# W_down's first visit: POOL subtracts the second halves of six of the seven operands, VectorE the rest

## The chip, the cores and the metric

The kernel runs on one core of a Trainium2 chip. The metric is the device time of one launch in microseconds (us), the median of the runs. Engines are named as in the profile: PE is TensorE, DVE is VectorE, ACT is ScalarE, POOL is GpSimd, SP issues most DMAs. SBUF is the on-chip memory, PSUM the memory that matmuls write.

## What is computed

One step of a decoder layer over 544 tokens (512 of a prompt, 32 of eight samples): RMSNorm, forgetting attention, output projection, and a feed-forward part with a squared ReLU. The change lies in the last product, `@ w_down`, in float32:

```python
def sq_relu_mlp(x, g, w_up, w_down):
    h = rms_norm(x, g) @ w_up
    return jnp.square(jax.nn.relu(h)) @ w_down
...
    hp = hp + sq_relu_mlp(hp, mlp_norm[i], w_up[i], w_down[i])
    hs = hs + sq_relu_mlp(hs, mlp_norm[i], w_up[i], w_down[i])
```

D_MODEL is 2048 and D_FF 8192. The tokens are handled in two halves of 272 (`HALF`).

## The kernel before

**Two parts of a number.** A float32 value x is split into hi, x rounded to the format of the fast matmul (float32r), and lo = x - hi. A product is three matmuls: w_hi by lo, w_hi by hi, w_lo by hi (L2474 to L2476). ScalarE makes each hi by a cast, VectorE each lo by a subtraction with two inputs in SBUF. This holds for weights (`w_hi`, `w_lo`, made by L1897 `rest_down`) and for operands (`d_fac`, from the raw values `d_raw`).

**Seven products.** W_up and W_down are multiplied by a scheme of the Strassen kind: 2 x 2 blocks, seven products in place of eight, with sums of weight blocks (`s_sum`, `s_diff`: L1907, L1916, L1921, L1926) and sums of operands. W_down is worked off in 32 visits (`NV`), each of seven products, n = 0 to 6, in the order D1, D7, D6, D2, D5, D4, D3. A product is two halves (h = 0, 1) of four chunks of 128 rows, so 2 x 4 x 3 matmuls with 272 columns. Halves of weights (128x512 values) go through four places; a cast of one waits until the half three before it has been used (`a_used`).

**The seven operands.** They are rows that W_up's blocks have written to HBM (`u_rows`, stored by POOL's queue, L865 to L872). In the first visit (v = 0) the whole of each operand is loaded (`load_operand`, L638, 1088 KB each), cast by ScalarE in two halves of 128x1088 (`operand_cast`, L1201) and subtracted by VectorE in two halves (`operand_rest`, L1883). Operand 0 is made before the visit, the others (n = 1 to 6) in it. From the second visit on one new row pair of each operand is brought in per visit (`pair_cast` L1207, `pair_rest` L1890).

**What sets the order.** The order on each engine is written out by hand; semaphores join the engines. VectorE counts its operand halves in `u_lo_made`, TensorE waits before each half product for the weights' `a_lo` and, in the first visit, for `u_lo_made` (L2467). VectorE's program around the first visit is a list: operand remainder, weight remainders, a sum of weights, and so on (L1983 to L2015). POOL's program ends with a loop over W_up's 32 blocks that stores each block's rows (L874); the stores of the last block (q = 31) wait for squares that ScalarE makes in the second visit. POOL computes nothing in the two W phases but eight subtractions near the beginning of W_up (L860) and the sum of squares before it (L796).

Of the kernel before, what the change touches and what calls it, by code (L numbers as in the profile page):

```python
# [9 lines left out]
ALU = mybir.AluOpType  # L10
# [6 lines left out]
def fox_layer(nc, x_prompt, x_sample, cache_k, cache_v, cache_logf, page_table, attn_norm, w_qkv, q_norm,  # L17
              k_norm, w_fgate, b_fgate, w_o, mlp_norm, w_up, w_down,
              y_prompt, y_sample, nk_prompt, nv_prompt, nf_prompt, nk_sample, nv_sample, nf_sample):
    _, SEQ, D = x_prompt.shape  # L20
    NB, DS, _ = x_sample.shape
    _, NPOOL, PAGE, NKV, HD = cache_k.shape
    NH = cache_logf.shape[3]
    NPG = page_table.shape[1]
# [24 lines left out]
    with ExitStack() as ctx:  # L49
        def sem(name):  # L50
            return ctx.enter_context(nc.semaphore(name))
# [5 lines left out]
        def at(name, shape, dt, offset=None):  # L57
            n = 4
            for s in shape[1:]:
                n *= s  # L60
            if offset is None:
                offset = top[0]
                top[0] += -(-n // 64) * 64
            return nc.alloc_sbuf_tensor_at(name, shape, dt, offset=offset), offset, offset + n

        def operand(name, offset):
            hi, _, e = at(name + "_hi", [P, UC, HALF], F32R, offset)
            return hi, at(name + "_lo", [P, UC, HALF], F32R, e)[0]
# [76 lines left out]
        d_raw = [at("d_raw0", [P, 3, 2, UC, HALF], F32, kq_at)[0], at("d_raw1", [P, 4, 2, UC, HALF], F32, act_at)[0]]  # L145
        d_fac = [at("d_fac0", [P, 3, 2, UC, HALF], F32R, kq_at)[0], at("d_fac1", [P, 4, 2, UC, HALF], F32R, act_at)[0]]
# [160 lines left out]
        cdiag_made = sem("cdiag_made")  # L307
# [56 lines left out]
        a_t = sem("a_t")  # L364
        u_stored = [sem(f"u_stored{i}") for i in range(7)]
        u_loaded, U_BASE = page_loaded[0:7], 16 * NB
        u_hi_made = sem("u_hi_made")
        u_lo_made = sem("u_lo_made")
        pair_loaded = [sem("pair_loaded0"), sem("pair_loaded1")]
# [9 lines left out]
        NQ = DFF // (2 * P)  # L379
# [9 lines left out]
        def w_half(w, r):  # L389
            return w[:, r // 2, (r % 2) * 4:(r % 2) * 4 + 4]  # L390
# [16 lines left out]
        U_T1, U_N4, U_B21, U_B22, U_B11, U_T2, U_T3 = range(7)  # L407
        PART = [U_B11, U_T3, U_T2, U_B21, U_T1, U_N4, U_B22]
        OPS = [slice(U_B11, U_T3 + 1), slice(U_T1, U_B22 + 1)]

        def part_of(tensors, part):
            return tensors[0][:, part - U_B11] if part >= U_B11 else tensors[1][:, part]
# [3 lines left out]
        def down_sum(n):  # L416

            return {D1: w_raw[:, A11], D2: w_raw[:, A12], D4: w_raw[:, A22], D6: s_diff, D3: s_diff}.get(n, s_sum)

        def down_part(n, h):  # L420
            return down_sum(n)[:, 4 * h:4 * h + 4, :]

        def down_bank(v, b):
            return ps[:, 3 * (v % 2) + b, 0:HALF]
# [304 lines left out]
        def _(pool):  # L729
# [133 lines left out]
            def store_row(q, i, part):  # L863
                pool.wait_ge(a_sq, 4 * q + i + 1)
                pool.dma_start(u_rows[q, :, part, :], t_buf[:, i]).then_inc(u_stored[part], 16)  # L865

            def store_sums(q):
                pool.wait_ge(a_t, 4 * q + 4)
                pool.dma_start(u_rows[q, :, U_T1, :], t1_row).then_inc(u_stored[U_T1], 16)
                pool.dma_start(u_rows[q, :, U_T2, :], t2_row).then_inc(u_stored[U_T2], 16)  # L870
                pool.dma_start(u_rows[q, :, U_T3, :], t_buf[:, C12]).then_inc(u_stored[U_T3], 16)
                pool.dma_start(u_rows[q, :, U_N4, :], n4_row[:]).then_inc(u_stored[U_N4], 16)  # L872

            for q in range(NQ):  # L874
                store_row(q, C11, U_B11)
                store_row(q, C22, U_B22)
                store_row(q, C21, U_B21)
                store_sums(q)


        @block.scalar
        def _(act):
# [326 lines left out]
            def cast_down(v, n, h):  # L1209

                g = QH * v + 2 * n + h
                if g < 4:
                    act.wait_ge(a_used, QH * NQ + g - 3)
                else:
                    act.wait_ge(a_used, A_END + g - 3)
                if n == D1:
                    act.wait_ge(quad_loaded[A11], down_arrived(v))
                elif n == D7:
                    act.wait_ge(a_sum, down_sums(v, 1))
                elif n == D6:  # L1220
                    act.wait_ge(a_sum, down_sums(v, 2))
                elif n == D2:
                    act.wait_ge(quad_loaded[A12], down_arrived(v))
                elif n == D5:
                    act.wait_ge(a_sum, down_sums(v, 3))
                elif n == D4:
                    act.wait_ge(quad_loaded[A22], down_arrived(v))
                else:
                    act.wait_ge(a_sum, down_sums(v, 4))
                nc.scalar.copy(w_half(w_hi, g % 4), down_part(n, h)).then_inc(a_hi, 1)  # L1230
# [134 lines left out]
        def _(dve):  # L1365
# [513 lines left out]
            def operand_rest(n, h):  # L1879

                dve.wait_ge(u_hi_made, 2 * n + h + 1)
                fac, raw, half = part_of(d_fac, PART[n]), part_of(d_raw, PART[n]), slice(4 * h, 4 * h + 4)
                nc.vector.tensor_tensor(fac[:, 1, half, :], raw[:, 1, half, :], fac[:, 0, half, :], ALU.subtract  # L1883
                                        ).then_inc(u_lo_made, 1)
# [8 lines left out]
            def rest_down(v, n, hs=(0, 1)):  # L1893
                for h in hs:
                    g = QH * v + 2 * n + h
                    dve.wait_ge(a_hi, A_END + g + 1)
                    nc.vector.tensor_tensor(w_half(w_lo, g % 4), down_part(n, h), w_half(w_hi, g % 4), ALU.subtract  # L1897
                                            ).then_inc(a_lo, 1)
# [89 lines left out]
            down_s3(0)  # L1988
            rest_down(0, D1, (1,))
            operand_rest(1, 0)  # L1990
            operand_rest(1, 1)
            rest_down(0, D7)
            down_s2(0)
            operand_rest(2, 0)
            operand_rest(2, 1)
            rest_down(0, D6)
            for i in (C12, C22, C21):
                add(NQ - 1, i)
            operand_rest(3, 0)
            operand_rest(3, 1)  # L2000
            rest_down(0, D2)
            down_s1(0)
            operand_rest(4, 0)
            operand_rest(4, 1)
            rest_down(0, D5)
            take_a(0)
            operand_rest(5, 0)
            operand_rest(5, 1)
            rest_down(0, D4)
            down_s4(0)  # L2010
            operand_rest(6, 0)
            operand_rest(6, 1)
            rest_down(0, D3)
            pair_rest(1, 0)
            down_s3(1)  # L2015
# [32 lines left out]
        def _(pe):  # L2048
# [411 lines left out]
            def down_product(v, n, bank, start):  # L2460

                fac, out = part_of(d_fac, PART[n]), down_bank(v, bank)
                for h in range(2):
                    g = QH * v + 2 * n + h
                    pe.wait_ge(a_lo, A_END + g + 1)
                    if v == 0:
                        pe.wait_ge(u_lo_made, 2 * n + h + 1)  # L2467
                    wh, wl = w_half(w_hi, g % 4), w_half(w_lo, g % 4)
                    for c in range(4 * h, 4 * h + 4):
                        r = (v + c) % UC  # L2470
                        if v and c == UC - 1:
                            pe.wait_ge(u_lo_made, 14 + 2 * (v - 1) + (PART[n] <= U_B22) + 1)
                        hi, lo = fac[:, 0, r, :], fac[:, 1, r, :]
                        pe.matmul(out, wh[:, c % 4], lo, start=start and c == 0, stop=False, skip_group_check=not start)  # L2474
                        pe.matmul(out, wh[:, c % 4], hi, start=False, stop=False, skip_group_check=not start)  # L2475
                        ins = pe.matmul(out, wl[:, c % 4], hi, start=False, stop=c == UC - 1, skip_group_check=not start)  # L2476
                    ins.then_inc(a_used, 1)
# [57 lines left out]
```

## Time and profile before

| | us |
|---|---|
| median of 3 runs | 2136.52 |
| lowest, highest | 2135.17, 2137.2 |
| the profiled execution | 2138.7 |
| its span | 2136.4 |

The profile is one execution. Its times start at the span's start. The first visit of W_down lies from about 1424 to 1453 us. "Idle before" in brackets is the time in which an engine did nothing before an instruction, with what released it; a group written as x2 has the time of both. An instruction's time has some 0.08 us of overlap with the next one's.

### The profile page before, as it was taken

What the parts mean: (1) busy time and instruction counts of PE and PEld (TensorE: products, weight loads), DVE (VectorE), ACT (ScalarE), POOL (GpSimd) and SP (SyncE); (2) the same over time, 40 slices, a digit from 0 to 9 for tenths busy, and PEclk for the clock granted to TensorE, in tenths of its full rate; (3) what the DMA queues carried; (4) which work ended last, traced back from release to release, by engine and by line L of the source; (5) the groups of instructions that cost most, each with busy time, mean ns of one, the idle gap of its engine ahead of it and who ended that gap; (6) DMA issues with size and microseconds to landing.
All of it is one profiled execution on the core that took longest, in us unless ns stands there. A gap on an engine that the chain in (4) does not pass through costs nothing.

```text
span 2136.4 us, 43197 instructions
## 1 busy us (share of the span) xinstructions
PE 2085.1 (98%) x16686; PEld 2021.4 (95%) x16686; DVE 1582.2 (74%) x2531; ACT 1030.9 (48%) x1959; POOL 307.4 (14%) x473
## 2 busy tenths in 40 slices
PE   8999999998999999999999999999999999999999
PEld 6999997676999989999999999989999999999999
DVE  6766654555433698888888888899878888887876
ACT  5433324555432455555555555565545454554554
POOL 2410002444111231111111111110000000000000
PEclk9999999999999999999999999999999999999999
DMA  5333235883222245455555545485454555454553
GB/s 167 89 90 89 79 104 184 264 251 117 71 83 87 60 117 157 137 151 142 146 144 144 151 137 156 132 276 165 138 152 137 146 144 143 137 144 136 167 169 107
DMA packets 436567, 299.58 MB, mean 140 GB/s; under 512 B 17586, under 2 KB 407444, under 8 KB 436420
## 3 DMA queue, kind: packets, MB, share of 16 engines
q1 hardware_dynamic: 423284, 265.41, 44.2%
q0 software_dynamic: 13088, 32.26, 4.5%
q8 instruction: 84, 1.38, 0.3%
q14 instruction: 63, 0.52, 0.1%
q10 hardware_dynamic: 48, 0.02, 0.0%
HBM read 259.16 MB, written 38.47 MB: 139 GB/s over the span
## 4 chain that ended last, share of the span: by engine, by line
PE 80%; DVE 7%; DMA 5%; issue 3%; ACT 3%; SPq 2%; POOL 0%; ACTq 0%; DVEq 0%
PE ps L2412 10%; PE ps L2415 10%; PE ps L2414 10%; PE ps L2474 8%; PE ps L2077 7%; PE ps L2476 7%; PE ps L2475 7%; PE ps L2078 7%; PE ps L2081 7%; DMA d_raw<-u_rows 4%; DVE w_lo L1897 1%; PE ps L2253 1%; DVE s_sum L1921 1%; PE ps L2278 1%; PE ps L2307 1%
## 5 line engine op out<-in xcount | busy, mean ns | idle before, releaser
L2474 PE MATMUL ps<-d_fac,w_hi 128*128 128x272 f32 x1792 | 523.6, 292 | 12.6 <-DVE w_lo L1897 7.5
L2476 PE MATMUL ps<-d_fac,w_lo 128*128 128x272 f32 x1792 | 518.2, 289 | 0.0
L2475 PE MATMUL ps<-d_fac,w_hi 128*128 128x272 f32 x1792 | 516.4, 288 | 0.0
L2474 PEld LDWEIGHTS ps<-d_fac,w_hi 128*128 128x128 f32 x1792 | 337.2, 188 | 19.2 <-issue 15.3
L2077 PE MATMUL ps<-act_lo,w_hi 128*128 128x272 f32 x1280 | 351.5, 292 | 1.3 <-DVE act_lo L1647 1.3
L2078 PE MATMUL ps<-act_hi,w_hi 128*128 128x272 f32 x1280 | 346.7, 289 | 0.0
L2475 PEld LDWEIGHTS ps<-d_fac,w_hi 128*128 128x128 f32 x1792 | 337.7, 188 | 0.0
L2476 PEld LDWEIGHTS ps<-d_fac,w_lo 128*128 128x128 f32 x1792 | 337.1, 188 | 0.0
L2081 PE MATMUL ps<-act_hi,w_lo 128*128 128x272 f32 x1280 | 266.2, 289 | 0.0
L2077 PEld LDWEIGHTS ps<-act_lo,w_hi 128*128 128x128 f32 x1280 | 242.2, 189 | 4.6 <-issue 3.1
L2078 PEld LDWEIGHTS ps<-act_hi,w_hi 128*128 128x128 f32 x1280 | 242.1, 189 | 0.0
L2412 PE MATMUL ps<-t_lo,w_hi 128*128 128x272 f32 x768 | 223.6, 291 | 4.6 <-issue 2.3
L2412 PE MATMUL ps<-b_lo,w_hi 128*128 128x272 f32 x768 | 223.3, 291 | 2.3 <-issue 2.0
L1369 DVE TENSOR_TENSOR w_lo<-w_raw,w_hi 128x1024 fp32r<-128x1024 f32 x80 | 98.0, 1224 | 168.8 <-ACT w_hi L888 168.7
L2415 PE MATMUL ps<-t_hi,w_lo 128*128 128x272 f32 x768 | 222.9, 290 | 0.0
L2415 PE MATMUL ps<-b_hi,w_lo 128*128 128x272 f32 x768 | 222.8, 290 | 0.0
L2414 PE MATMUL ps<-t_hi,w_hi 128*128 128x272 f32 x768 | 221.7, 289 | 0.0
L2414 PE MATMUL ps<-b_hi,w_hi 128*128 128x272 f32 x768 | 221.7, 289 | 0.0
L2081 PEld LDWEIGHTS ps<-act_hi,w_lo 128*128 128x128 f32 x1280 | 201.0, 189 | 0.0
L888 ACT CAST w_hi<-w_raw 128x1024 fp32r<-128x1024 f32 x80 | 83.7, 1046 | 237.6 <-PE ps L2081 237.6
L1129 ACT CAST w_hi<-s_sum 128x512 fp32r<-128x512 f32 x192 | 116.0, 621 | 140.5 <-PE ps L2415 73.2
L1129 ACT CAST w_hi<-w_raw 128x512 fp32r<-128x512 f32 x192 | 119.1, 622 | 109.4 <-PE ps L2415 107.7
(286 smaller groups left out, 4419.6 us busy)
## 6 DMA issues: line engine op xcount, KB each, us to landing
w_raw<-in_w_up SPq DMA_DIRECT2D x128, 512.0 KB, 6.4
w_raw<-in_w_down SPq DMA_DIRECT2D x100, 512.0 KB, 5.0
w_raw<-in_w_qkv SPq DMA_DIRECT2D x48, 512.0 KB, 3.8
u_rows<-t_buf POOLq DMA_DIRECT2D x128, 136.0 KB, 2.1
d_raw<-u_rows SPq DMA_DIRECT2D x31, 544.0 KB, 4.0
w_raw<-in_w_o SPq DMA_DIRECT2D x32, 512.0 KB, 4.0
v_page<-in_cache_v SPq DMA_DIRECT2D x64, 256.0 KB, 5.4
d_raw<-u_rows SPq DMA_DIRECT2D x31, 408.0 KB, 5.7
```

What stands on the lines that cost most here:

```text
L888: nc.scalar.copy(w_hi[:, k % 2], w_raw[:, k % 4]).then_inc(w_hi_made, 1)
L1129: nc.scalar.copy(w_half(w_hi, (QH * q + n) % 4), factor(n)).then_inc(a_hi, 1)
L1369: nc.vector.tensor_tensor(w_lo[:, k % 2], w_raw[:, k % 4], w_hi[:, k % 2], ALU.subtract).then_inc(w_lo_made, 1)
L2077: pe.matmul(out[:, a, :], wh, l[:, cols], start=start, stop=False)
L2078: pe.matmul(out[:, a, :], wh, h[:, cols], start=False, stop=False)
L2081: ins = pe.matmul(out[:, a, :], wl, h[:, cols], start=False, stop=stop)
L2412: pe.matmul(out, wh[:, c % 4], lo[:, c], start=start and c == 0, stop=False, skip_group_check=not start)
L2414: pe.matmul(out, wh[:, c % 4], hi[:, c], start=False, stop=False, skip_group_check=not start)
L2415: ins = pe.matmul(out, wl[:, c % 4], hi[:, c], start=False, stop=c == UC - 1, skip_group_check=not start)
L2474: pe.matmul(out, wh[:, c % 4], lo, start=start and c == 0, stop=False, skip_group_check=not start)
L2475: pe.matmul(out, wh[:, c % 4], hi, start=False, stop=False, skip_group_check=not start)
L2476: ins = pe.matmul(out, wl[:, c % 4], hi, start=False, stop=c == UC - 1, skip_group_check=not start)
```

## The change

POOL makes the second half (h = 1) of the operand remainders n = 1 to 6. VectorE keeps their first halves, both halves of operand 0, and all of the weights. POOL counts its six in `u_lo_pool`, a semaphore that served POOL in the attention part (`cdiag_made`) and stands at 16 (`NH`) by then; TensorE waits for that one at h = 1 of these products. `lo_by_dve` is the count of VectorE's own halves, used in the later visits too. POOL's six stand in its program behind the stores of block 30 and ahead of those of block 31.

```diff
+        u_lo_pool, U_LO_BASE = cdiag_made, NH
...
+        POOL_RESTS = range(1, 7)
+
+        def lo_by_dve(n, h):
+            return 2 * n + h + 1 - sum(2 * k + 1 <= 2 * n + h for k in POOL_RESTS)
...
-            for q in range(NQ):
+            def store_all(q):
                 store_row(q, C11, U_B11)
                 store_row(q, C22, U_B22)
                 store_row(q, C21, U_B21)
                 store_sums(q)
+
+            def operand_rest(n):
+
+                pool.wait_ge(u_hi_made, 2 * n + 2)
+                fac, raw, half = part_of(d_fac, PART[n]), part_of(d_raw, PART[n]), slice(4, 8)
+                nc.gpsimd.tensor_tensor(fac[:, 1, half, :], raw[:, 1, half, :], fac[:, 0, half, :], ALU.subtract
+                                        ).then_inc(u_lo_pool, 1)
+
+            for q in range(NQ - 1):
+                store_all(q)
+            for n in POOL_RESTS:
+                operand_rest(n)
+            store_all(NQ - 1)
...
             operand_rest(1, 0)
-            operand_rest(1, 1)
             rest_down(0, D7)
             down_s2(0)
             operand_rest(2, 0)
-            operand_rest(2, 1)
...
-                    if v == 0:
-                        pe.wait_ge(u_lo_made, 2 * n + h + 1)
+                    if v == 0 and h == 1 and n in POOL_RESTS:
+                        pe.wait_ge(u_lo_pool, U_LO_BASE + n)
+                    elif v == 0:
+                        pe.wait_ge(u_lo_made, lo_by_dve(n, h))
```

VectorE at the second and third product of the first visit, before (operands in `d_raw`/`d_fac`, weights in `w_raw`, `s_sum`, `s_diff`, `w_lo`):

```order
L1883 TENSOR_TENSOR d_fac_118<-d_raw_116,d_fac_118 128x1088 x2
L1897 TENSOR_TENSOR w_lo<-s_sum,w_hi 128x512 x2
L1916 TENSOR_TENSOR s_diff<-s_sum,w_raw 128x1024
L1883 TENSOR_TENSOR d_fac_118<-d_raw_116,d_fac_118 128x1088 x2
L1897 TENSOR_TENSOR w_lo<-s_diff,w_hi 128x512 x2
L1792 TENSOR_TENSOR t_buf<-ps,c_buf 128x272
```

The same place in the changed kernel (its lines are numbered some 19 higher here):

```order
L1902 TENSOR_TENSOR d_fac_118<-d_raw_116,d_fac_118 128x1088
L1916 TENSOR_TENSOR w_lo<-s_sum,w_hi 128x512 x2
L1935 TENSOR_TENSOR s_diff<-s_sum,w_raw 128x1024
L1902 TENSOR_TENSOR d_fac_118<-d_raw_116,d_fac_118 128x1088
L1916 TENSOR_TENSOR w_lo<-s_diff,w_hi 128x512 x2
L1811 TENSOR_TENSOR t_buf<-ps,c_buf 128x272
```

One of each pair of operand remainders is gone; the rest of the order is the same.

POOL's last instructions in the changed kernel, from the sums of block 30 on; `u_rows` are the stored rows:

```order
L875 DMA u_rows<-tmp_c 128x272
L876 DMA u_rows<-tmp_c 128x272
L877 DMA u_rows<-t_buf 128x272
L878 DMA u_rows<-n_row 128x272
L890 TENSOR_TENSOR d_fac_118<-d_raw_116,d_fac_118 128x1088 x2
L890 TENSOR_TENSOR d_fac_119<-d_raw_117,d_fac_119 128x1088 x4
L871 DMA u_rows<-t_buf 128x272 x3
```

The six subtractions stand between the stores of two blocks; before, the stores followed one another.

## Rows read from the trace of the kernel before

**Rows 1.** The page: busy time of each engine in the whole span.

```profile
PE 2085.1 (98%) x16686; PEld 2021.4 (95%) x16686; DVE 1582.2 (74%) x2531; ACT 1030.9 (48%) x1959; POOL 307.4 (14%) x473
```

**Rows 2.** Busy times in 1415-1450: length, PE, PEld, DVE, ACT, POOL; clock; DMA.

```profile
1415.00:1450.00 35.00, 28.20 (x216) 27.16 (x214) 34.54 (x43) 26.93 (x41) 2.14 (x4) 1.00 0.91 281
```

**Rows 3.** Timeline of PE: visit's start, and matmuls after idle time (start, us, idle).

```profile
1423.89 0.29 PE L2474 MATMUL ps<-d_fac,w_hi 128*128 128x272 f32 x1
...
1431.62 0.36 PE L2474 MATMUL ps<-d_fac,w_hi 128*128 128x272 f32 x1 [1.50 <-issue]
...
1436.75 0.39 PE L2474 MATMUL ps<-d_fac,w_hi 128*128 128x272 f32 x1 [1.88 <-DVE w_lo L1897]
...
1441.54 0.36 PE L2474 MATMUL ps<-d_fac,w_hi 128*128 128x272 f32 x1 [1.51 <-issue]
...
1445.45 0.39 PE L2474 MATMUL ps<-d_fac,w_hi 128*128 128x272 f32 x1 [0.65 <-DVE w_lo L1897]
...
1450.24 0.36 PE L2474 MATMUL ps<-d_fac,w_hi 128*128 128x272 f32 x1 [1.51 <-issue]
```

**Rows 4.** Timeline of DVE in the first visit.

```profile
1423.68 2.49 DVE L1883 TENSOR_TENSOR d_fac<-d_raw,d_fac 128x1088 fp32r<-128x1088 f32 x2
1426.09 1.29 DVE L1897 TENSOR_TENSOR w_lo<-s_sum,w_hi 128x512 fp32r<-128x512 f32 x2
...
1433.60 2.49 DVE L1883 TENSOR_TENSOR d_fac<-d_raw,d_fac 128x1088 fp32r<-128x1088 f32 x2 [0.43 <-ACT d_fac L1201]
1436.01 1.29 DVE L1897 TENSOR_TENSOR w_lo<-w_raw,w_hi 128x512 fp32r<-128x512 f32 x2
```

**Rows 5.** Timeline of ACT: casts of operands 1 to 4, both halves together.

```profile
1421.59 2.10 ACT L1201 CAST d_fac<-d_raw 128x1088 fp32r<-128x1088 f32 x2
...
1425.14 2.11 ACT L1201 CAST d_fac<-d_raw 128x1088 fp32r<-128x1088 f32 x2
...
1432.46 2.10 ACT L1201 CAST d_fac<-d_raw 128x1088 fp32r<-128x1088 f32 x2 [2.44 <-DMA d_raw<-u_rows]
...
1435.79 2.11 ACT L1201 CAST d_fac<-d_raw 128x1088 fp32r<-128x1088 f32 x2
```

**Rows 6.** Chain of waits, 1421.5 to 1437: the load of operand 3.

```profile
1421.97 10.47 DMA d_raw<-u_rows
```

**Rows 7.** POOL's and DVE's timelines at 580; durations (min/median/max ns) of three lines.

```profile
579.91 1.35 POOL L796 TENSOR_TENSOR tmp_c<-tmp_c,tmp_b 128x544 f32<-128x544 f32 x1 [9.92 <-ACT tmp_b L1065]
...
580.28 1.28 DVE L1703 SCALAR_TENSOR_TENSOR b_lo<-xT,gains,b_hi 128x272 fp32r<-128x272 f32 x1 [0.66 <-ACT b_hi L1074]
...
L1703 DVE SCALAR_TENSOR_TENSOR b_lo<-xT,gains,b_hi x7: 1283/1291/1296, 580.3 to 732.5; 128x272 fp32r<-128x272 f32 x7
...
L1714 DVE SCALAR_TENSOR_TENSOR b_lo<-xT,gains,b_hi x7: 501/502/505, 567.7 to 725.4; 128x272 fp32r<-128x272 f32 x7
...
L860 POOL TENSOR_TENSOR t_lo<-t_raw,t_hi x8: 762/1203/2686, 749.6 to 763.8; 128x272 fp32r<-128x272 f32 x8
```

**Rows 8.** Timelines of DVE and POOL between 740 and 765.

```profile
740.29 0.45 DVE L1724 TENSOR_TENSOR t_lo<-t_raw,t_hi 128x272 fp32r<-128x272 f32 x1 [1.06 <-ACT t_hi L1094]
...
756.94 2.69 POOL L860 TENSOR_TENSOR t_lo<-t_raw,t_hi 128x272 fp32r<-128x272 f32 x1 [5.50 <-ACT t_hi L1107]
...
759.27 2.08 DVE L1757 TENSOR_TENSOR w_lo<-s_diff,w_hi 128x512 fp32r<-128x512 f32 x2
...
759.58 5.46 POOL L860 TENSOR_TENSOR t_lo<-t_raw,t_hi 128x272 fp32r<-128x272 f32 x5
```

**Rows 9.** PE after idle time, and two windows: the granted clock stands third from last.

```profile
741.85 0.36 PE L2412 MATMUL ps<-t_lo,w_hi 128*128 128x272 f32 x1 [2.31 <-issue]
...
740.00:744.00 4.00, 2.15 (x14) 2.18 (x15) 3.31 (x7) 3.07 (x8) 4.00 (x4) 0.91 0.00 0
744.00:748.00 4.00, 4.00 (x20) 3.80 (x20) 4.00 (x7) 3.01 (x8) 4.00 (x3) 0.67 0.02 4
```

**Rows 10.** Timeline of POOL: the stores of W_up's last block.

```profile
1466.28 1.71 POOL L865 DMA_DIRECT2D u_rows<-t_buf  x3 [47.60 <-ACT t_buf L1143]
```

More of the change, by code:

```diff
@@ L1999, in _ @@
             operand_rest(3, 0)
-            operand_rest(3, 1)
             rest_down(0, D2)
@@ L2003, in _ @@
             operand_rest(4, 0)
-            operand_rest(4, 1)
             rest_down(0, D5)
@@ L2007, in _ @@
             operand_rest(5, 0)
-            operand_rest(5, 1)
             rest_down(0, D4)
@@ L2011, in _ @@
             operand_rest(6, 0)
-            operand_rest(6, 1)
             rest_down(0, D3)
@@ L2471, in down_product @@
                         if v and c == UC - 1:
-                            pe.wait_ge(u_lo_made, 14 + 2 * (v - 1) + (PART[n] <= U_B22) + 1)
+                            pe.wait_ge(u_lo_made, lo_by_dve(6, 1) + 2 * (v - 1) + (PART[n] <= U_B22) + 1)
                         hi, lo = fac[:, 0, r, :], fac[:, 1, r, :]
```

## The prediction

> **What bounds the kernel now.** I read the busy times first: TensorE is busy for 98% of the span [rows 1], so what the change can be worth is what TensorE waits for in the place that is changed. The change touches only the first visit of W_down. The busy times of the stretch 1415 to 1450 us show what is special there: VectorE is busy 34.54 of 35 us and TensorE only 28.20 [rows 2]. VectorE is the bound of this visit. TensorE's timeline has the price. The visit begins at 1423.89, and before five of its later products TensorE idles 1.50, 1.88, 1.51, 0.65 and 1.51 us [rows 3], 7.05 us in all. Those waits end at the weight remainders (w_lo, L1897) that VectorE makes behind the operand remainders (d_fac, L1883). VectorE's timeline shows the queue: two L1883 from 1423.68, then two L1897 from 1426.09, so one L1883 costs the queue (1426.09 - 1423.68)/2 = 1.20 us and one L1897 0.60; before the fourth product two L1883 from 1433.60, two L1897 from 1436.01 [rows 4], and TensorE starts at 1436.75.
>
> A second limit stands behind VectorE: the load of the fourth operand runs 10.47 us, from 1421.97 [rows 6], and ScalarE's cast of it can start only at 1432.46 [rows 5]. Nothing in the change moves that load.
>
> **What the change removes.** Six L1883 leave VectorE, 6 x 1.20 = 7.2 us of a queue that hardly idles. Were that all, the fourth product could start 1.20 us earlier (its first weight remainder is then made behind one L1883 after 1433.60, not two): 1435.55. From there the products run nearly back to back: 0.6 us of wait is left before the fifth, because ScalarE casts the fifth operand until 1435.79 + 2.10 = 1437.9 [rows 5] and the fifth's weights behind it; then the products end the visit at 1448.3. (A product is 24 matmuls, 3.03 us; with the tail of its last one it fills the 3.26 us from 1441.54 to 1445.45 - 0.65 [rows 3].) Before, it ended 3.03 us after 1450.24, at 1453.27. The gain would be 5.0 us, not 7.2, since the load bounds it.
>
> **What it adds.** Six tensor_tensor of 128x1088 on POOL. POOL has none of that size in the trace. Its 272 columns take 0.76 us at the least and its 544 columns 1.35 [rows 7], so a column costs (1.35 - 0.76)/272 = 2.2 ns, and 1088 columns take 0.76 + 816 x 0.0022 = 2.56 us. POOL is free for it: it stands in the queue behind the stores of the second last block of W_up, and those of the last come only at 1466.28 [rows 10], so that the six now stand ahead of them costs nothing. Each result is due one half product (1.51 us) after the first half starts, and POOL starts when ScalarE has cast the second half (n = 1: 1421.59 + 2.10 = 1423.69; n = 2: 1425.14 + 2.11 = 1427.25; n = 3: 1432.46 + 2.10 = 1434.56 [rows 5]). With POOL undisturbed that is in time: 1434.56 + 2.56 = 1437.1, due at 1435.55 + 1.51 = 1437.06. New waits on POOL's semaphore would cost some tenths.
>
> **But the two engines don't run side by side.** While POOL added 544 columns (from 579.91, 1.35 us), VectorE's scalar_tensor_tensor of 272 columns, issued at 580.28, took 1.28 us; the same work on the same shape without POOL beside it takes 0.50 [rows 7]. It ended at 581.56, so it ran from 581.06: it stood still for 0.78 us, until 0.2 us before POOL's end. Seven of seven such pairs show 1.28 to 1.30 us [rows 7]. Around 760 it is mutual: POOL's five operations of 272 columns from 759.58 take 5.46 us, not 5 x 0.76, and VectorE's pair of L1757 from 759.27 takes 2.08 us [rows 8], not the 1.29 of its like [rows 4]. They take turns, whole instruction by whole instruction. Both of VectorE's inputs come from SBUF in all of these, and the same holds for nearly all that it does in the first visit.
>
> So each moved remainder takes 1.20 us off VectorE's queue and puts a standstill in its place. POOL's operation becomes ready while VectorE runs one of its own (the queue is full), gets its turn at the end of that, and VectorE's next instruction stands until 0.2 us before POOL is done: 2.56 - 0.2 = 2.35 us. The bounds: nothing, if no instruction of VectorE with two SBUF inputs is due then (one such, at 740.29, took its normal 0.45 us beside a tensor_scalar of POOL [rows 8], so one operand on POOL may not block; the new operations have two); and the full 2.56 us. I take 2.35, as the 544-column pairs are nearest in kind. The net price is 2.35 - 1.20 = 1.15 us each, 6.9 us for six.
>
> Walked through: VectorE ends its remaining L1883 of n = 1 at 1423.68 + 1.20 = 1424.88 [rows 4]. POOL's, ready since 1423.75, takes its turn until 1427.46. The weights of the second product, due next, are made at 1427.3 to 1427.98, not from 1426.09, and TensorE starts on them at 1428.1: 1.2 us late (before: no wait). POOL's n = 2 is ready by then, takes the next turn until 1430.5, and the second half of these weights comes out at 1431.0, 1.5 us after TensorE wants it. The sum of the third product, its casts, one L1883 (1.20) and its weights follow: it starts at 1434.05, not 1431.62. ScalarE's cast of the fourth operand slips with it to 1435.65; POOL's turn then runs from 1436.8 to 1439.3, the weights are made behind it, and the fourth product starts at 1439.95, not 1436.75. In the same way the fifth starts at 1445.9 (before 1441.54), the sixth at 1451.1 (1445.45) and the seventh at 1457.0 (1450.24). The lateness grows as 1.2, 2.4, 3.2, 4.4, 5.6, 6.8 us, a little over a microsecond for each operation of POOL. The load is no limit any more. The visits behind are as before: VectorE and TensorE are shifted alike, and a TensorE that is busy all the time gives nothing back. I forecast +6.8 us.
>
> The Trainium skill says the same of the mechanism (SBUF — State Buffer, section Who interferes with whom): an instruction of VectorE with two SBUF inputs contends with one of GpSimd that reads SBUF, and whichever starts first holds the shared ports for its whole length. The trace agrees, with the 1.28 us in place of 0.50. A reader who moves work by counting busy time alone gets the gain of 5.0 us; with the page's rule he gets a loss.
>
> **The clock** could add to it. After TensorE idled 2.31 us (to 741.85) its granted clock fell from 2.4 to 1.2 GHz: means of 0.91 and 0.67 over two stretches of 4 us [rows 9] are (0.09 + 0.33) x 4/0.5 = 3.3 us at the half. In the first visit the waits of 1.88 us and less left it at 1.00 [rows 2, 3]. In the walk two waits are longer than that (before the fourth product, 2.9, and before the sixth, 2.15). A fall costs at most half of 3.3 us, but both stand before long waits that take up most of it, so I put nothing in the forecast and 2 x 1.65 = 3.3 us in its upper end.
>
> **The time.** The profiled execution took 2138.7 us with a span of 2136.4; the median of the runs is 2136.52. The difference is one of the visit alone, so I add it to the median: 2136.5 + 6.8 = 2143.3 us.
>
> **Rivals.**
> A, no blocking at this size, or only where it doesn't matter: the mechanism of the removed 1.20 us, with the load of the fourth operand as the limit, 5.0 us faster, 2131.5. It decides the case if VectorE's next instruction runs at its normal duration beside POOL's. Against it: seven of seven pairs. 0.10.
> B, partial blocking: VectorE gets in between parts of a long operation of POOL, or half of the standstills meet a time when it waits anyway (before 1433.60 it waited 0.43 us for ScalarE). The point of balance is 1.20 us per operation; three blocked in place of six give 3 x 2.35 - 6 x 1.20 = -0.15 us, about 2136.4; four or five give up to +4.2. 0.18.
> C, POOL starves: it doesn't get its turn between instructions of VectorE that stand ready. One row is for it: POOL's subtraction of 272 columns at 756.94 took 2.69 us [rows 8], far more than the one instruction of VectorE that it should wait for. Then TensorE waits for POOL at the second halves: in the second product until VectorE's next read of PSUM, at about 1429.7, plus 2.56 us, so 1432.3 in place of 1428.4, and less in the later ones, where VectorE waits for casts. I price it at +5 (of +4 to +8), 2141.5; slower too. 0.12.
> The forecast, taking turns: 0.60.
>
> **How the numbers follow.** What a measurement of this kernel can tell from no change is about 0.2%, 4.3 us: faster is under 2132.2, slower over 2140.8. Slower: the forecast and C but for the share that stays under 4.3 us (the forecast with VectorE's waits hiding two standstills): 0.72. Same: 0.18. Faster: 0.10. The range goes from the balance point of B, 2136.0, to 6 x (2.56 - 1.20) = 8.2 plus the clock's 3.3, 2148.0; it leaves out A and the lower edge of B.
>
> **What would show it.** In the changed kernel's profile six tensor_tensor on POOL of about 2.6 us, up to 3.8 with their wait; beside them VectorE instructions of 128x512 at some 2.9 to 3.0 us, not 0.68; the products' starts later by the steps above; VectorE still busy through the visit, which ends near 1460 and not 1453.3. Were these VectorE instructions at 0.68 us and the fourth product at 1435.6, rival A is right. Were POOL's operations at 4 us and more with waits of TensorE for POOL, C is. The forecast is wrong if POOL's operation takes much less than 2.56 us, or if the blocked instruction is released at POOL's first part.

## The result, and the profile after

The changed kernel takes 2142.07 us, the median of 9 runs (2139.61 to 2143.97); the kernel before took 2135.48 us beside it (9 runs, 2133.83 to 2137.53). The ratio is 1.0027, its 95% interval 1.0018 to 1.0035: slower by 6.6 us, where 6.8 were forecast. The profiled execution has a span of 2142.2 us, 5.8 more than that of before.

POOL's timeline in the first visit (start, us, engine, line; L890 is the moved subtraction):

```profile
1424.52 8.23 POOL L890 TENSOR_TENSOR d_fac<-d_raw,d_fac 128x1088 fp32r<-128x1088 f32 x2 [5.11 <-ACT d_fac L1220]
1435.85 2.53 POOL L890 TENSOR_TENSOR d_fac<-d_raw,d_fac 128x1088 fp32r<-128x1088 f32 x1 [3.11 <-ACT d_fac L1220]
1439.18 2.70 POOL L890 TENSOR_TENSOR d_fac<-d_raw,d_fac 128x1088 fp32r<-128x1088 f32 x1 [0.80 <-ACT d_fac L1220]
1447.76 2.74 POOL L890 TENSOR_TENSOR d_fac<-d_raw,d_fac 128x1088 fp32r<-128x1088 f32 x1 [5.88 <-ACT d_fac L1220]
1450.80 2.62 POOL L890 TENSOR_TENSOR d_fac<-d_raw,d_fac 128x1088 fp32r<-128x1088 f32 x1 [0.30 <-ACT d_fac L1220]
```

The shortest is 2.53 us, where 2.56 were worked out. VectorE's timeline in the same time, the answer to [rows 4] (L1902 was L1883, L1916 was L1897, L1935 was L1916):

```profile
1425.62 1.28 DVE L1916 TENSOR_TENSOR w_lo<-s_sum,w_hi 128x512 fp32r<-128x512 f32 x2
1427.59 2.80 DVE L1935 TENSOR_TENSOR s_diff<-s_sum,w_raw 128x1024 f32<-128x1024 f32 x1 [0.68 <-DVE w_lo L1916]
1430.31 3.58 DVE L1902 TENSOR_TENSOR d_fac<-d_raw,d_fac 128x1088 fp32r<-128x1088 f32 x1
...
1436.07 3.46 DVE L1902 TENSOR_TENSOR d_fac<-d_raw,d_fac 128x1088 fp32r<-128x1088 f32 x1
1439.46 3.57 DVE L1916 TENSOR_TENSOR w_lo<-w_raw,w_hi 128x512 fp32r<-128x512 f32 x2
1442.95 1.21 DVE L1940 TENSOR_TENSOR s_sum<-w_raw 128x1024 f32<-128x1024 f32 x1
...
1448.23 5.74 DVE L1916 TENSOR_TENSOR w_lo<-w_raw,w_hi 128x512 fp32r<-128x512 f32 x2
```

Each of these instructions has a normal duration elsewhere: 1.28 us for L1902, 1.28 for a pair of L1916, 1.22 for 1024 columns. What is above that is standstill: 1.58 + 2.30 + 2.18 + 2.29 + 4.46 = 12.8 us for six operations of POOL, 2.1 each. The last pair stood twice. Off against it are the six instructions taken away, 7.2 us, which leaves 5.6 us.

VectorE's idle times make up the rest. Before L1935 it idled 0.68 us, where it had not before. The row puts this down to a w_lo of its own, but the chain of waits shows a load, and L1935 does wait for a block of W_down (start, us):

```profile
1415.90 10.41 DMA w_raw<-in_w_down
...
1426.92 0.67 issue
```

That block landed at 1427.51; in the kernel before, whose VectorE came to this sum one L1883 later, it had landed half a microsecond before it was needed (1426.76 against 1427.29). With another 0.10 us of idle time, and the 0.43 us of [rows 4] gone, the queue is 12.8 - 7.2 + 0.68 + 0.10 - 0.43 = 6.0 us longer.

TensorE's timeline, the answer to [rows 3], with the visit's start and the middle of the second product:

```profile
1424.63 0.29 PE L2489 MATMUL ps<-d_fac,w_hi 128*128 128x272 f32 x1
...
1429.04 0.29 PE L2491 MATMUL ps<-d_fac,w_lo 128*128 128x272 f32 x1
1429.45 0.36 PE L2489 MATMUL ps<-d_fac,w_hi 128*128 128x272 f32 x1
...
1434.60 0.57 PE L2489 MATMUL ps<-d_fac,w_hi 128*128 128x272 f32 x1 [3.41 <-DVE w_lo L1916]
1442.48 0.40 PE L2489 MATMUL ps<-d_fac,w_hi 128*128 128x272 f32 x1 [2.11 <-DVE w_lo L1916]
1446.07 0.36 PE L2489 MATMUL ps<-d_fac,w_hi 128*128 128x272 f32 x1 [0.30 <-issue]
1451.11 0.39 PE L2489 MATMUL ps<-d_fac,w_hi 128*128 128x272 f32 x1 [1.78 <-DVE w_lo L1916]
1454.03 0.39 PE L2489 MATMUL ps<-d_fac,w_hi 128*128 128x272 f32 x1 [1.15 <-DVE w_lo L1916]
1457.01 0.36 PE L2489 MATMUL ps<-d_fac,w_hi 128*128 128x272 f32 x1 [1.21 <-DVE w_lo L1916]
```

TensorE's long waits still end at VectorE's `w_lo`. Once it waited for POOL: matmuls follow one another at 0.13 us here, but the second half of the second product began at 1429.45, 0.28 us late, just behind the end of POOL's first subtraction (1424.52 + 4.79 = 1429.31). To compare kernels I count from the first matmul of the visit (1423.89 before, 1424.63 after), since the executions reach it some tenths apart. The third product starts at +9.97 us (before +7.73), the fourth at +17.85 (+12.86), the fifth at +21.44 (+17.65), the sixth at +26.48 (+21.56), the seventh at +32.38 (+26.35), and the second visit at +35.69 (+29.66): 6.03 us late. The third visit starts at +59.04 (+52.13), 6.91 late: another 0.9 us is lost in the second visit.

TensorE's clock fell in the visit, which it did not before:

```profile
1430.00:1435.00 5.00, 1.59 (x12) 1.41 (x11) 5.00 (x4) 2.75 (x5) 2.74 (x1) 0.89 1.11 374
1435.00:1440.00 5.00, 5.00 (x24) 5.00 (x23) 5.00 (x6) 4.10 (x6) 3.35 (x2) 0.50 1.12 364
1440.00:1445.00 5.00, 2.89 (x22) 2.57 (x22) 5.00 (x4) 0.74 (x2) 1.88 (x1) 0.93 0.32 89
```

(Length, PE, PEld, DVE, ACT, POOL, then the granted clock, DMA share, GB/s.) After the idle 3.41 us it is at 1.2 GHz, and the third product takes 5.8 us in place of 3.3, both with the tail of the last matmul. It hid: the weights of the fourth product came only at 1442.4, behind two standstills, 2.1 us after the slow product had ended.

### The profile page after: what moved, and what is told of

The parts are those of the page before. It is cut to its first block, busy times and chain, and to the rows that moved or that the text cites. A ratio compares the mean times of both kernels' runs of the same rounds, so it can differ in the third digit from the quotient of the medians.

```text
span 2142.2 us, 43197 instructions
## 1 busy us (share of the span) xinstructions
PE 2086.0 (97%) x16686; PEld 2021.3 (94%) x16686; DVE 1588.2 (74%) x2525; ACT 1031.1 (48%) x1959; POOL 324.5 (15%) x479
## 4 chain that ended last, share of the span: by engine, by line
PE 80%; DVE 7%; DMA 5%; issue 3%; ACT 3%; SPq 2%; POOL 0%; DVEq 0%; ACTq 0%
PE ps L2425 10%; PE ps L2428 10%; PE ps L2427 10%; PE ps L2489 8%; PE ps L2491 7%; PE ps L2490 7%; PE ps L2090 7%; PE ps L2091 7%; PE ps L2094 7%; DMA d_raw<-u_rows 3%; DVE w_lo L1916 2%; PE ps L2266 1%; PE ps L2291 1%; DMA w_raw<-in_w_down 1%; DVE d_fac L1909 1%
```

## The experiments

Seven kernels, each timed beside the kernel before. "Late" is the start of the second visit against the first matmul of the first, less the 29.66 us of before.

| kernel | POOL's part | late, us | time - time before, us | ratio, 95% |
|---|---|---|---|---|
| the change | six subtractions | +6.03 | +6.6 | 1.0018 to 1.0035 |
| e1_memset | six times two memsets | -3.45 | -3.9 | 0.9973 to 0.9991 |
| e2_copy | six copies | -1.20 | -1.1 | 0.9983 to 1.0001 |
| e3_four | 24 subtractions of a quarter | +6.52 | +7.2 | 1.0024 to 1.0051 |
| e5_twice | twelve subtractions | +21.0 | +22.1 | 1.0081 to 1.0112 |
| e4_three | operands 4, 5, 6 | +3.91 | +4.0 | 1.0010 to 1.0028 |
| e4_first | operand 1 | +0.62 | 0.0 | 0.9995 to 1.0013 |
| e6_order | none | +0.30 | -0.7 | 0.9987 to 1.0005 |

**e1_memset: POOL writes and doesn't read.**

```diff
-                nc.gpsimd.tensor_tensor(fac[:, 1, half, :], raw[:, 1, half, :], fac[:, 0, half, :], ALU.subtract
-                                        ).then_inc(u_lo_pool, 1)
+                nc.gpsimd.memset(fac[:, 1, half, :].bitcast(F32), 0.0).then_inc(u_lo_pool, 1)
+                pool.wait_ge(u_lo_pool, U_LO_BASE + 2 * n - 1)
+                nc.gpsimd.memset(fac[:, 1, half, :].bitcast(F32), 0.0).then_inc(u_lo_pool, 1)
...
-                        pe.wait_ge(u_lo_pool, U_LO_BASE + n)
+                        pe.wait_ge(u_lo_pool, U_LO_BASE + 2 * n)
```

> POOL writes each of its six operand halves with zeros twice (two memsets of 128x1088) and reads nothing; the subtraction is left out, the order and the counts of VectorE's work stay those of the changed kernel. Theory (POOL's reads of SBUF and VectorE's second input exclude each other, instruction by instruction): no VectorE instruction is stretched, 128x512 stay at 0.68 us, the fourth product starts 1.2 us or so earlier than before, and the time is 4 to 5 us under the kernel before. Rival (what costs is that TensorE waits on one more engine's semaphore, or POOL's place in the chain): the time stays some 5 us over the kernel before.

Measured: 2132.39 us against 2136.32, -3.9 us. VectorE's timeline beside POOL's memsets (those of n = 2 fill 1427.01 to 1429.08):

```profile
1427.64 1.28 DVE L1903 TENSOR_TENSOR d_fac<-d_raw,d_fac 128x1088 fp32r<-128x1088 f32 x1
1428.85 1.29 DVE L1917 TENSOR_TENSOR w_lo<-s_diff,w_hi 128x512 fp32r<-128x512 f32 x2
...
1434.06 1.29 DVE L1903 TENSOR_TENSOR d_fac<-d_raw,d_fac 128x1088 fp32r<-128x1088 f32 x1 [2.87 <-ACT d_fac L1221]
```

No instruction is stretched. The same kind of waits and the same order, with POOL's reads gone, turn 6.6 us of loss into 3.9 us of gain (by the interval 1.9 to 5.8; the trace has the third visit 2.4 us earlier). The rival that blamed the new wait or POOL's place in the chain falls. The gain stops short of the 4 to 5 us that I had expected, and of the 5.0 us of the prediction's rival A. One part is lost at the place that A named: VectorE now waits 2.87 us for ScalarE's cast of the fourth operand, whose load landed 0.6 us later after the visit's start than before (cast from 1432.93), so the fourth product starts 0.3 us earlier and not 1.2. TensorE idled 3.33 us there and its clock fell (mean 0.76 from 1434 to 1438), so this product took 4.5 us, where one at full clock takes 3.0. What each of the two is worth was not separated. Another 1.0 us is lost in the second visit (explained below).

**e2_copy: POOL reads one input.**

```diff
-                nc.gpsimd.tensor_tensor(fac[:, 1, half, :], raw[:, 1, half, :], fac[:, 0, half, :], ALU.subtract
-                                        ).then_inc(u_lo_pool, 1)
+                nc.gpsimd.tensor_copy(fac[:, 1, half, :], raw[:, 1, half, :]).then_inc(u_lo_pool, 1)
```

> POOL copies its six halves in place (one input in SBUF) and subtracts nothing. Row 740.29 of before let a two-input VectorE instruction run beside a one-input one of POOL. If one input on POOL does not block: as with zeros, 4 to 5 us under the kernel before, VectorE at normal durations. If any read of POOL blocks: VectorE's 128x512 of 0.68 us are stretched by nearly the length of the copy (some 1.2 to 2.7 us), and the time is from 1 to 7 us over the kernel before.

Measured: 2135.22 us against 2136.32, -1.1 us (the interval just includes no change). VectorE's stretched instructions, beside copies of 1.13 us at the least:

```profile
1427.78 2.18 DVE L1901 TENSOR_TENSOR d_fac<-d_raw,d_fac 128x1088 fp32r<-128x1088 f32 x1
...
1437.31 2.17 DVE L1901 TENSOR_TENSOR d_fac<-d_raw,d_fac 128x1088 fp32r<-128x1088 f32 x1
...
1442.17 2.18 DVE L1915 TENSOR_TENSOR w_lo<-w_raw,w_hi 128x512 fp32r<-128x512 f32 x2
1444.28 2.11 DVE L1944 TENSOR_TENSOR s_diff<-w_raw,s_diff 128x1024 f32<-128x1024 f32 x1
```

A copy blocks as well, for 0.90 us. Both of the expected ranges missed: I had put "blocks" with a loss. The time is better because 0.90 is less than the 1.20 us that each moved instruction saves: the standstills are 4.2 us in sum, for five of the six copies (the first ran while VectorE idled), against 7.2 us saved. Of the 3.0 us between them 1.2 are left at the visit's end; VectorE's longer waits for loads take most of the rest (1.21 us before L1934, 0.65 before the fourth operand's L1901). The point of balance is what counts, not whether there is a standstill.

**e3_four: the same subtraction in quarters.**

```diff
-                nc.gpsimd.tensor_tensor(fac[:, 1, half, :], raw[:, 1, half, :], fac[:, 0, half, :], ALU.subtract
-                                        ).then_inc(u_lo_pool, 1)
+                for c in range(4, 8):
+                    ins = nc.gpsimd.tensor_tensor(fac[:, 1, c, :], raw[:, 1, c, :], fac[:, 0, c, :], ALU.subtract)
+                ins.then_inc(u_lo_pool, 1)
```

> POOL's six subtractions of 128x1088 become 24 of 128x272, nothing left out. Theory (turns of whole instructions): no VectorE instruction is stretched by more than some 0.7 us, but four of them are for each operand; the standstill in sum is 4 x 0.6 = 2.4 us for each operand as with one long one, and the time stays 5 to 8 us over the kernel before. Rival (a standstill costs by its length, because one long one hits the weights that TensorE wants next): short turns let VectorE through and the loss falls to under 3 us.

Measured: 2143.53 us against 2136.32, +7.2 us. POOL's whole work, VectorE beside it, and TensorE:

```profile
1423.76 34.56 POOL L891 TENSOR_TENSOR d_fac<-d_raw,d_fac 128x272 fp32r<-128x272 f32 x24 [5.10 <-ACT d_fac L1221]
```

```profile
1428.53 1.84 DVE L1903 TENSOR_TENSOR d_fac<-d_raw,d_fac 128x1088 fp32r<-128x1088 f32 x1
1430.29 2.42 DVE L1917 TENSOR_TENSOR w_lo<-s_diff,w_hi 128x512 fp32r<-128x512 f32 x2
```

```profile
1442.04 0.36 PE L2490 MATMUL ps<-d_fac,w_hi 128*128 128x272 f32 x1 [2.58 <-POOL d_fac L891]
```

Now nearly every VectorE instruction with two SBUF inputs stands, most for 0.57 us (1.84 - 1.28; the pair twice, 2.42 - 1.29), 12.1 us in all. But for POOL's first, the two engines alternate, one instruction each: POOL's 24 take 34.56 us, 1.44 each, where one alone takes 0.77. The loss is the same in size, but TensorE now waits for POOL. Here shorter instructions changed who was late, and not by much how much was lost: the expectation held, its rival (under 3 us) fell.

**e5_twice: each subtraction doubled.**

```diff
                 nc.gpsimd.tensor_tensor(fac[:, 1, half, :], raw[:, 1, half, :], fac[:, 0, half, :], ALU.subtract
                                         ).then_inc(u_lo_pool, 1)
+                pool.wait_ge(u_lo_pool, U_LO_BASE + 2 * n - 1)
+                nc.gpsimd.tensor_tensor(fac[:, 1, half, :], fac[:, 1, half, :], fac[:, 0, half, :], ALU.subtract
+                                        ).then_inc(u_lo_pool, 1)
```

> POOL subtracts each of its six halves twice (the second time from its own result, so these operands are wrong), TensorE waits for the second. Theory: each operand stops VectorE for a second 2.3 us; where VectorE or TensorE has no slack left, that is 6 x 2.3 = 14 us more than the changed kernel, some 20 us over the kernel before; 12 to 24 with falls of TensorE's clock. Rival (only the amount of POOL's work on TensorE's chain counts): POOL is idle for 3 to 6 us between its operations in the changed kernel, so a second 2.6 us is mostly hidden and the time rises by under 6 us.

Measured: 2158.38 us against 2136.32, +22.1 us: 15.5 more than the change, for six more operations, 2.6 each. Of these 2.6 the standstills are 2.2 (25.9 us in sum against 12.8). Most of the rest is the clock: it stood at 0.50 from 1464 to 1476, and the seventh product filled 5.1 us in place of 3.3, which nothing hid. POOL's and VectorE's timelines show which input matters:

```profile
1441.32 2.96 POOL L890 TENSOR_TENSOR d_fac<-d_raw,d_fac 128x1088 fp32r<-128x1088 f32 x1
1444.36 2.56 POOL L893 TENSOR_TENSOR d_fac<-d_fac 128x1088 fp32r<-128x1088 f32 x1
```

```profile
1441.84 0.43 DVE L1814 TENSOR_TENSOR t_buf<-ps,c_buf 128x272 f32<-128x272 f32 x1
1442.19 2.39 DVE L1814 TENSOR_TENSOR t_buf<-c_buf 128x272 f32<-128x272 f32 x1
1444.50 0.43 DVE L1814 TENSOR_TENSOR t_buf<-ps,c_buf 128x272 f32<-128x272 f32 x1
1444.85 3.22 DVE L1905 TENSOR_TENSOR d_fac<-d_raw,d_fac 128x1088 fp32r<-128x1088 f32 x1
```

Three additions of one shape: the two with one input in PSUM run in 0.43 us while an operation of POOL runs; the one with both inputs in SBUF takes 2.39.

**e4_three and e4_first: fewer operands.**

```diff
-        POOL_RESTS = range(1, 7)
+        POOL_RESTS = (4, 5, 6,)
...
-                        pe.wait_ge(u_lo_pool, U_LO_BASE + n)
+                        pe.wait_ge(u_lo_pool, U_LO_BASE + POOL_RESTS.index(n) + 1)
...
             operand_rest(1, 0)
+            operand_rest(1, 1)
```

(likewise for operands 2 and 3; e4_first has `(1,)` and gives VectorE back those of 2 to 6.)

> POOL subtracts the second halves of the operands 4, 5 and 6 alone; VectorE has those of 1, 2 and 3 back. Theory (each moved half costs a standstill of 2.3 us and saves 1.2): the first four products start as in the kernel before, the fifth, sixth and seventh 1.1, 2.2 and 3.4 us later, and the time is 3 to 4 us over the kernel before, half of the change's loss. Rival (the loss stands in the early products, where the long wait and the fall of TensorE's clock are): under 1.5 us over it.

> POOL subtracts the second half of operand 1 alone. In the changed kernel this one took 4.79 us, and TensorE started the second product without a wait. Theory: one standstill of VectorE behind the second product's weights, +1.1 us on the sum for the third product, of which the wait for the load of operand 3 (0.43 us of VectorE's idle time before) takes some: 0.5 to 1.5 us over the kernel before at the visit's end. Rival (a first operation on POOL that doesn't stop VectorE is free): the visit ends 0.5 to 1.2 us earlier than in the kernel before.

Measured: +4.0 us with three (2139.96 against 2135.93), +0.0 with the first alone (2135.96). In e4_three the first four products start as before (the fourth at +12.76, before +12.86), and the visit ends 3.9 us late: 1.3 for each. So the loss does not hang on the early products. VectorE's timeline shows all three standstills close together:

```profile
1438.24 3.62 DVE L1902 TENSOR_TENSOR d_fac<-d_raw,d_fac 128x1088 fp32r<-128x1088 f32 x1
1441.78 3.60 DVE L1916 TENSOR_TENSOR w_lo<-s_sum,w_hi 128x512 fp32r<-128x512 f32 x2
1445.31 2.75 DVE L1950 TENSOR_TENSOR xT<-xT,c_buf 128x272 f32<-128x272 f32 x1
```

They are 2.33, 2.32 and 2.32 us. All lie ahead of the sixth product's weights, so the fifth, sixth and seventh start 1.0, 4.5 and 4.2 us late, where 1.1, 2.2 and 3.4 were expected. With 3.6 us saved, and 0.1 us less idle, VectorE's queue is 3.3 us late at the end, 1.1 for each, as the theory has it. The other 0.6 us is TensorE's: it idled 2.34 us before the sixth product, its clock fell (0.50 from 1450 to 1452), and that product took 4.5 us.

With the first alone the visit ends 0.6 us late, in the expected range, but the time cannot tell it from nothing. Here the standstill was half hidden, since VectorE was waiting for the weight block anyway (1.05 us):

```profile
1428.27 2.43 DVE L1935 TENSOR_TENSOR s_diff<-s_sum,w_raw 128x1024 f32<-128x1024 f32 x1 [1.05 <-issue]
```

It stood 2.43 - 1.22 = 1.21 us, and 1.21 + 1.05 - 1.20 - 0.43 (the idle time of [rows 4], gone) = 0.6.

**e6_order: another use of the same reading.** No subtraction on POOL; VectorE's second halves step behind the first weights.

```diff
             operand_rest(1, 0)
-            operand_rest(1, 1)
-            rest_down(0, D7)
+            rest_down(0, D7, (0,))
+            operand_rest(1, 1)
+            rest_down(0, D7, (1,))
```

(likewise for the other five.)

> The kernel before, POOL without any subtraction, with VectorE's order changed: the second half of each operand 1 to 6 stands behind the first half of that product's weights, not ahead of it. Theory (VectorE's queue is what TensorE waits for, at each product's first half): each product's first half starts up to 1.2 us earlier and its second half waits some 0.3 us; the visit ends 0.7 to 1.2 us earlier, and the time falls by about 1 us. Rival (the visit's end hangs on VectorE's total alone): the visit ends where it did, within 0.3 us.

Measured: 2135.27 against 2135.93, no difference that can be told (0.9987 to 1.0005). The products did start earlier, the third by 1.2 us, the seventh by 0.9 (at +25.46, before +26.35). But the second visit began with a new wait:

```profile
1456.25 0.36 PE L2480 MATMUL ps<-d_fac,w_hi 128*128 128x272 f32 x1 [0.98 <-DVE w_lo L1897]
```

Its first weights stand in VectorE's queue behind all of the first visit's work, and that had not become less. The second visit began 0.3 us later than before. My expectation fell and its rival stood: the visit's end goes by VectorE's total.

## Why the prediction was right

**VectorE is the bound; TensorE's waits end at its queue: right.** e1_memset takes the same instructions off the queue without a standstill and gains 3.9 us; the change lengthened VectorE's queue by 6.0 us and the visit by 6.0.

**POOL's operation, 2.56 us: right** (2.53 at the least). It came from two smaller sizes in the trace, a slope and a start.

**The standstill, 2.35 us each: right for a fully hit one** (2.30, 2.18, 2.29, twice 2.23). The first operation stopped VectorE for only 1.58, because VectorE was idle when POOL's turn began: it waited for the weight block, a wait that the sum left out. Standstills were 12.8 us in place of 14.1, the net 5.6 in place of 6.9; the 0.35 us that VectorE's idle times grew by bring it to 6.0.

**The walk: right at the end, wrong on the way.** It had the second product 1.2 us late; it started without a wait. POOL's first subtraction, ready at 1424.5, did not get its turn behind VectorE's running instruction, as assumed, but only when VectorE waited at 1426.9; it took 4.8 of the 8.23 us. That is the behaviour of rival C, for this one operation. The cast of the fourth operand did not slip with VectorE to 1435.65, but ran from 1433.68, when its load had landed. The third product was then 2.2 us late (walk 2.4), the fourth 5.0 (3.2): POOL's third operation started beside VectorE's addition from PSUM at once and stopped the L1902 of 1436.07, and the fourth stopped the weights behind it, where the walk had one standstill ahead of these weights. From the fifth on: 3.8, 4.9, 6.0, where the walk has 4.4, 5.6, 6.8.

**"The visits behind are as before": off by 0.9 us.** That term the prediction put at nothing. In the second visit VectorE waited 1.05 us:

```profile
1455.56 5.23 DMA w_raw<-in_w_down
1460.79 1.04 issue
1461.83 1.23 DVE s_diff L1935
```

(Chain of waits: start, us.) The last two of the next visit's weight blocks are loaded once VectorE has formed the sum L1945; between that sum and the one that needs the last of the blocks VectorE now has one L1902 less, so the load is no longer hidden. Before, this sum followed at once. e1_memset and e2_copy, where all six are gone from VectorE too, lose 1.0 us in the same visit. In e4_three, e4_first and e6_order the visit is as long as before, within 0.15 us; so it is in e3_four and e5_twice, where VectorE has one L1902 less too but stands still between the two sums. By luck the errors nearly cancel: the first visit's end is 0.8 us less late than the 6.8 of the walk, the second visit adds 0.9. That is 6.9 by the trace at the third visit, 6.6 by the medians, 5.8 by the two profiled spans.

**The clock: right to leave it out here, its length too small.** It fell once, for nearly seven microseconds (the windows give 0.11 x 5/0.5 + 5 + 0.07 x 5/0.5 = 6.8), twice the 3.3 that I had taken from [rows 9], and VectorE's lateness covered it. In two other kernels a fall was not fully covered: the last products at the low clock cost 0.6 us in e4_three and some 1.8 in e5_twice.

**Slips in the figures.** Five blocked operations of rival B give 5 x 2.35 - 7.2 = 4.6 us, not 4.2. The 0.72 for slower is the whole of 0.60 and 0.12, with no share taken off. Neither moves the forecast.

**The Trainium skill's rule** (SBUF — State Buffer, Who interferes with whom) names what was found: two SBUF inputs on VectorE against a GpSimd instruction that reads SBUF, not against one that only writes. The runs agree in each part: memset 0, copy 0.90, subtraction 2.3 us, and 0.43 us unchanged with an input from PSUM. An instruction that ran was never broken into; who comes next is another matter (last section). [Rows 8] had one row that seemed to say otherwise, 740.29 beside POOL's tensor_scalar. The copies show that one input on POOL is enough to block, and so did the kernel before, a few rows on:

```profile
737.78 11.87 POOL L856 TENSOR_SCALAR t_b<-xT,gains 128x272 f32<-128x272 f32 x8
```

```profile
743.12 1.54 DVE L1757 TENSOR_TENSOR w_lo<-w_raw,w_hi 128x512 fp32r<-128x512 f32 x2
```

POOL's eight tensor_scalars stand ahead of the eight subtractions L860 at the beginning of W_up. The one beside 740.29 took 0.96 us; the other seven took 1.25 to 2.20, and VectorE's pair beside them took 1.54 in place of 1.29. Why the one row escaped I can't say.

## What to carry to other kernels

Before work is moved from VectorE to POOL, compare two numbers: what one instruction costs VectorE's queue, and how long POOL's version takes where it reads SBUF. In this kernel, where VectorE's neighbours have two SBUF inputs, the second less 0.2 us was VectorE's standstill (2.3 of 2.53, 0.90 of 1.13), and moving can pay only if that is the smaller. What stopped nothing here were POOL's writes without reads and any work beside VectorE instructions that read PSUM; cutting the work in pieces didn't help. Taking work off a full queue also brings forward what it waits for next: two loads that had been hidden showed up, for 0.7 and 1.0 us. And where an engine's queue is the bound, reordering inside it moves the wait to the next boundary unless the total falls.

## What the runs showed that I had not expected

POOL does not always get the next turn. The subtraction of operand 1 took 4.79 us in e4_first and e5_twice, as in the change, its first quarter 3.03 us in e3_four against 0.77, and its copy 3.36 us against 1.13 at the least: each time it let two more remainders w_lo of VectorE pass and started when VectorE idled. The row of 756.94 [rows 8] is of this kind in all nine traces (2.68 to 2.69 us): POOL started there only when VectorE read PSUM, at 758.92. In these fourteen cases POOL's instruction had begun 0.08 to 0.10 us after one of VectorE's with two SBUF inputs, and from W_up on no other instruction of POOL that reads SBUF had that distance; one that began 0.14 us after (e4_three, 1441.92) got the next turn. Whether the distance is the cause is open, since no run changed it alone. It is worth about a microsecond here: the passed instructions are just those that TensorE wanted next.
